# A two-layer diffusion step on one core: key factor, output product and state update moved within the turns of the backward GLA sweep

## What was changed

It reorders; no instruction is added or dropped. `k1` goes from behind the third level (level 2) to the head of the turn, on ScalarE and VectorE. The output product of the tile before, one head behind each of levels 2, 3, 4 and 5 on TensorE, becomes two heads behind level 2 and two behind level 3. ScalarE's `o_take` goes from the last level to level 5, and VectorE's `state_step` from behind the last level to level 5. The store of the new backward state goes from turn 2, level 2 to turn 1, level 5.

```diff
@@ factor_order
             for a, tile in enumerate(TURNS):
+                if tile != 1:
+                    out.append(("k1", tile, 0))
                 for level in range(NL):
...
                     if level == 1 and a:
                         out += closing(TURNS[a - 1])
-                    if level == 2 and tile != 1:
-                        out.append(("k1", tile, 0))
@@ ScalarE
             for a, tile in enumerate(TURNS):
+                if tile != 1:
+                    exp_factor("k1", tile)
                 for level in range(NL):
...
-                    if level == 2 and tile != 1:
-                        exp_factor("k1", tile)
-                    if level == 2 and a == 2:
+                    if level == 5 and a:
+                        o_take(a - 1)
+                    if level == 5 and a == 1:
                         act.wait_ge(st_ready, 1)
                         act.dma_start(io["new_state_bwd"][0, 0].rearrange("h k v -> k h v"), st[0][:]).then_inc(st_out, 16)
-                    if level == 6 and a:
-                        o_take(a - 1)
@@ VectorE
             for a, tile in enumerate(TURNS):
+                if tile != 1:
+                    scale("k1", tile)
                 for level in range(NL):
...
-                    if level == 2 and tile != 1:
-                        scale("k1", tile)
-                if a:
-                    dve.wait_ge(ob_ready, a)
-                    if a == 2:
-                        dve.wait_ge(st_in, 16)
-                    state_step(1, TURNS[a - 1])
+                    if level == 5 and a:
+                        dve.wait_ge(ob_ready, a)
+                        if a == 2:
+                            dve.wait_ge(st_in, 16)
+                        state_step(1, TURNS[a - 1])
@@ TensorE
-                    if 2 <= level < 6 and a:
-                        att_out(a - 1, level - 2, level - 1)
+                    if level in (2, 3) and a:
+                        att_out(a - 1, 2 * (level - 2), 2 * (level - 1))
```

## The program it belongs to

```python
def step(S, inp):
    qc, kc, vc, gc = inp
    bc = jnp.cumsum(gc, axis=2)
    o = jnp.einsum('bhcd,bhde->bhce', qc * jnp.exp(bc), S)
    diff = bc[:, :, :, None, :] - bc[:, :, None, :, :]
    decay = jnp.exp(jnp.where(causal, diff, -jnp.inf))
    att = jnp.einsum('bhid,bhijd->bhij', qc, decay * kc[:, :, None, :, :])
    o = o + jnp.einsum('bhij,bhje->bhie', att, vc)
    bl = bc[:, :, -1:, :]
    S = (jnp.exp(bl[:, :, 0, :])[..., None] * S
         + jnp.einsum('bhcd,bhce->bhde', kc * jnp.exp(bl - bc), vc))
    return S, o
...
of, sf = gla_chunk_scan(q, k, v, gf, s0f)
ob, sb = gla_chunk_scan(rev(q), rev(k), rev(v), rev(gb), s0b)
o = (of + rev(ob)).transpose(0, 2, 1, 3)
```

## The kernel as it stood

| | |
|---|---|
| median of 3 runs (lowest to highest) | 2924.95 us (2918.95 to 2925.11) |
| the profiled execution: own time; span of its trace | 2918.95 us; 2917.2 us |
| TensorE, VectorE, ScalarE, GpSimd busy | 95%, 51%, 43%, 5% of the span |
| chain that ended last | TensorE 82%, ScalarE 5%, GpSimd 5%, VectorE 4%, DMA 2% |
| granted TensorE clock, mean | 0.986 |

### Its profile

One profiled execution on the slowest core, in us unless ns is written; L12 is line 12 of the kernel. 1 busy time (PEld: TensorE's weight loads), 2 busy tenths in 40 slices (PEclk: granted clock), 3 DMA queues, 4 the chain that ended last, 5 costly groups with the idle time before them and its releaser, 6 DMA issues.

```text
span 2917.2 us, 39696 instructions
## 1 busy us (share of the span) xinstructions
PE 2775.0 (95%) x15219; PEld 2435.1 (83%) x15219; DVE 1491.8 (51%) x2282; ACT 1267.0 (43%) x2058; POOL 158.5 (5%) x260
## 2 busy tenths in 40 slices
PE   5999999999999999999999997878999999999998
PEld 3878887789999999999898776666799999999997
DVE  4255666554545445444412558974545454445444
ACT  5144444444334434333323666654444443334333
POOL 0000000000000000000000009910000000000000
PEclk9999999999999999999999999998999999999999
DMA  7643333434344444444223431024344444444443
GB/s 265 213 132 109 95 95 108 137 110 124 122 130 144 123 127 146 123 126 126 78 58 118 134 119 43 1 87 166 109 123 123 123 148 126 125 127 151 123 127 110
DMA packets 301702, 355.53 MB, mean 122 GB/s; under 512 B 22230, under 2 KB 244892, under 8 KB 300540
## 3 DMA queue, kind: packets, MB, share of 16 engines
q1 hardware_dynamic: 293840, 333.36, 36.8%
q10 hardware_dynamic: 5708, 12.42, 1.2%
q0 software_dynamic: 2016, 7.86, 0.7%
HBM read 338.27 MB, written 15.34 MB: 121 GB/s over the span
## 4 chain that ended last, share of the span: by engine, by line
PE 82%; ACT 5%; POOL 5%; DVE 4%; DMA 2%; issue 1%; SPq 1%; ACTq 0%; DVEq 0%
PE ps L1983 37%; PE ps L2044 26%; PE ps L1794 8%; PE ps L2100 4%; PE ps L1755 2%; PE ps L1848 1%; PE ps L1875 1%; POOL dd L685 1%; POOL dd L686 1%; PE ps L1811 1%; DVE t_g L1456 1%; POOL dd L681 1%; POOL dd L682 1%; ACT junk_n L904 1%; ACT p_hi L752 1%
## 5 line engine op out<-in xcount | busy, mean ns | idle before, releaser
L1274 DVE TENSOR_TENSOR p_lo<-p_raw,p_hi 128x1024 fp32r<-128x1024 f32 x507 | 620.0, 1224 | 676.8 <-ACT p_hi L752 676.5
L752 ACT ACTIVATE p_hi<-p_raw 128x1024 fp32r<-128x1024 f32 x507 | 533.6, 1053 | 547.7 <-DMA p_raw<-mlp_w 406.8
L2044 PE MATMUL ps<-hm_hi,p_hi 128*128 128x384 f32 x1536 | 517.2, 337 | 4.8 <-DVE hm_lo L1295 4.0
L2044 PE MATMUL ps<-hm_hi,p_lo 128*128 128x384 f32 x1536 | 517.1, 337 | 0.0
L2044 PE MATMUL ps<-hm_lo,p_hi 128*128 128x384 f32 x1536 | 515.7, 336 | 0.0
L1983 PE MATMUL ps<-p_hi,hid_hi 128*128 128x512 f32 x1152 | 362.5, 395 | 1.9 <-DVE p_lo L1274 1.9
L1983 PE MATMUL ps<-p_lo,hid_hi 128*128 128x512 f32 x1152 | 357.2, 391 | 0.0
L1983 PE MATMUL ps<-p_hi,hid_lo 128*128 128x512 f32 x1152 | 356.5, 391 | 0.0
L954 ACT ACTIVATE relu<-ps 128x384 f32<-128x384 f32 x192 | 94.4, 492 | 539.6 <-PE ps L2044 539.6
L1499 DVE TENSOR_TENSOR sqr<-relu 128x384 f32<-128x384 f32 x192 | 107.1, 558 | 388.8 <-ACT relu L954 388.8
L2044 PEld LDWEIGHTS ps<-hm_hi,p_hi 128*128 128x128 f32 x1536 | 289.4, 188 | 14.1 <-DVE hm_lo L1295 4.5
(11 more groups left out here) (233 smaller groups left out, 3702.2 us busy)
## 6 DMA issues: line engine op xcount, KB each, us to landing
p_raw<-mlp_w SPq DMA_DIRECT2D x384, 512.0 KB, 3.8
mod_p<-mod_w SPq DMA_DIRECT2D x80, 512.0 KB, 3.9
p_raw<-gla_w_in SPq DMA_DIRECT2D x56, 512.0 KB, 3.6
p_raw<-gla_w_out SPq DMA_DIRECT2D x24, 512.0 KB, 3.2
mod_w<-mod_w SPq DMA_DIRECT2D x8, 1024.0 KB, 18.9
p_raw<-ab_w_in SPq DMA_DIRECT2D x14, 512.0 KB, 5.3
p_raw<-ab_w_out SPq DMA_DIRECT2D x12, 512.0 KB, 3.6
p_raw<-ab_w_out SPq DMA_DIRECT2D x24, 256.0 KB, 3.9
```

The costliest lines, as they stand in the source:

```text
L752: nc.scalar.activation(p_hi[s][:, :, 0:width], p_raw[s][:, :, 0:width], ACT.Copy).then_inc(pan_hi, 1)
L1274: V.tensor_tensor(p_lo[s][:, :, 0:width], p_raw[s][:, :, 0:width], p_hi[s][:, :, 0:width].bitcast(F32), ALU.subtract).then_inc(pan_lo, 1)
L2044: mm = M.matmul(ps[:, b, 0:GN], w[s][:, c, :], x[:, c, :], start=(c == 0 and x is hi and w is p_hi), stop=(c == DC - 1 and w is p_lo))
```

## Forecast, written ahead of the run

The prediction took GpSimd to bound the middle turns at 17.3 us. Its terms, +2 for seven turns, +0.5 for the first and -2 at the end, gave about +0.5 us, within run spread: 2924 us, range 2917 to 2929.

## Timing with the edit

Run time went up by 0.75%.

| | before | after |
|---|---|---|
| median (lowest to highest), 4 runs each | 2921.95 us (2917.31 to 2925.11) | 2944.14 us (2940.27 to 2944.73) |
| span of the profiled execution | 2917.2 us | 2939.8 us |
| first gram to first turning of the forward sweep | 1754.95 to 1916.50, 161.6 us | 1753.91 to 1939.67, 185.8 us |
| four middle turns, from last gram to last gram | 69.22 us, 17.3 each | 80.86 us, 20.2 each |
| granted TensorE clock in those four turns | 1.00 | 0.87 |

The kernel became slower: ratio 1.0075, 95% interval 1.0055 to 1.0094, under 1% but clear of the noise. All of it lies in the backward sweep, 24.2 us longer; the part ahead is 1.0 us shorter and the part behind 0.6 us (24.2 - 1.0 - 0.6 = 22.6, the difference of the spans).

A forecast was written before the change was run, and what follows sets the result against it.

The forecast's parts named there:

- GpSimd sets the pace of the middle turns, and the change can only make it wait: Middle turns of the sweep: GpSimd is busy all 17.30 us, so the change cannot shorten them, only make GpSimd wait.
- The loop through double output products, placing and state step takes 17.5 to 17.8 us, 0.3 us a turn: Third gram to next third gram, TensorE and VectorE: 17.5 to 17.8 us against GpSimd's 17.3; +2 us over seven turns.
- At the end about 2 us come back: Sweep's end: about 1.7 us of TensorE's 2.21 us last wait goes, perhaps 2.5 with the output wait; -2 in the sum.
- 0.5 us more in the first turn: First turn: 0.6 us of k1 on ScalarE comes before a gap buffer is freed, +0.5 us.
- The rival: TensorE and VectorE loop costs a full 1.2 us in seven turns, end gives nothing back: about 2934 us; slower 0.08.

## Afterwards

### Why the prediction was wrong

The kernel became 0.75% slower (2921.95 to 2944.14 us, ratio 1.0075, interval 1.0055 to 1.0094); forecast was no change, 2924 us, at most 2929. The main cause, and the larger part of the loss in the sweep, is TensorE's clock: the new order gives TensorE two waits of about 2 us in each turn, where there was one of 1.8 us, and the granted clock falls in the middle turns from 1.00 to 0.87. When these waits were filled with products that nobody reads, the clock was 1.00 again and the kernel took 2932.72 instead of 2944.14 us, in spite of the added work; the sweep fell from 185.8 to 170.1 us, against 161.6 before the change. That is about half of the loss by the kernel times and two thirds by the sweep. The second cause is the order itself, which at the full clock makes a turn 18.6 instead of 17.3 us; even with the clock back the kernel stayed above 2929 us.

- **GpSimd sets the pace of the middle turns, and the change can only make it wait.** Right. It was busy for 17.30 of 17.30 us of a turn before; its work stayed the same (69.5 us in four turns) and it waited 11.3 us in them afterwards. So there was nothing to gain in the middle turns and only something to lose.
- **The loop through double output products, placing and state step takes 17.5 to 17.8 us, 0.3 us a turn.** This step failed in its size: 18.6 us at the full clock, 1.3 us a turn. The first part was right: from the third gram to the placing of the fifth it took 6.34 us, the sum had 6.3 to the end of that gram. The part behind, a placing, the state step and some 15 operations in a row, was taken as VectorE's own durations. Two waits inside it were missed: VectorE's writing of `kh` waits for TensorE's turning of the old one (0.54 us in a turn at full clock at that place, up to 1.9); and the first exponential of a turn, with only two factor banks, must now wait for q1's scaling. (ScalarE's taking of the output, moved to level 5, waited 1.66 us as well, but the last level's exponential behind it was done at 1847.37 us and VectorE read it at 1849.06, so this wait cost nothing there.) With the fillers in, putting k1 back made the turn 18.2 us and putting the state step back 17.95 us; changing the output product alone in the kernel before made it 17.5 us and the kernel 2927.94 us (ratio 1.0027).
- **The clock had no place in the sum.** This is the other step that failed, and in the sweep the dearer one. TensorE counted as the engine with room (busy for 14.1 of 17.3 us), so its new waits were given no price. A gram behind a wait of 2.20 us took 2.07 instead of 1.16 us, in a stretch with a granted clock of 0.59; as TensorE's products are links in the path that frees GpSimd's buffers, the slower products lengthened the turn, to 20.2 us.
- **At the end about 2 us come back.** Right as a mechanism, somewhat large in size: TensorE's last wait fell from 2.21 to 0.82 us. But from the last gram to the first turning of the forward sweep it was 6.8 us before and 8.4 us after, since the gram and the products now ran at the lower clock. With the waits filled it was 5.5 us, a gain of 1.3 us.
- **0.5 us more in the first turn.** This cannot be told from the traces. From the first to the last gram of that turn it was 18.1 us before and 16.6 us after, but 18.8 us in the changed kernel with the state step put back, whose first turn has the same program. In the kernel before, ScalarE waited in this turn for the transfer of `og_scratch`, so the start of the sweep moves by more than the term.
- **The rival, 1.2 us in each of seven turns and 2934 us,** had the order's cost in a middle turn nearly right (1.3 us at the full clock). That its time lies near the 2932.72 us of the kernel with the waits filled is partly luck: the turns behind the first cost 11.3 us there, and a first turn shorter by 1.4 us and an end shorter by 1.3 us took some of it back. It too lacked the clock.

What stays open: the fillers keep TensorE at work and the clock up, but which of the two waits brings it down was not tried apart. Two such waits are not needed. With the state step alone put back, one wait of 3.12 us and one of 0.54 us were left, the clock was 0.89 and the kernel took 2933.34 us. With the output product alone changed, one wait of 2.2 to 2.5 us a turn was followed by the lower clock in four of seven turns. In the kernel before, one of 1.8 us was so in one turn of seven. Among these three kernels the clock fell more often behind the longer wait; why it fell in one turn and not in another was not found.

### What to carry to other kernels

When a change moves work between engines that hand over small pieces, walk the loop with the waits for reuse of buffers in it (who must have read the old contents), not only with the durations: an operation moved ahead can wait on a turning that comes late, and one more entry in a two-bank rotation makes the entry behind it wait for another owner. And price new waits of TensorE even where it has room: if the timeline shows waits of about 2 us growing or coming together in a repeated turn, look up the granted clock just behind such waits. If a reorder lengthens such waits, a run with harmless products in them tells in one step how much of the loss is clock and how much is order.

### What was not expected of the hardware

The same gram of 8 instructions took 1.16 us and 2.07 us in the same kernel, 2.36 to 3.15 us were taken by an update of 1.89 us, and the granted clock went from 1.00 to about 0.6 and back within a turn of 20 us. No wait of TensorE in the middle turns was longer than 2.2 us. Adding 4 x 256 and 8 x 128 columns of useless products to nearly every turn made the changed kernel 11.4 us faster.
